# Feed-forward blocks of a two-layer decoder step by seven block products a weight slab

### Which function is being tuned?

```python
def rmsnorm(x, g):
    xf = x.astype(jnp.float32)
    y = xf * lax.rsqrt(jnp.mean(xf * xf, axis=-1, keepdims=True) + NORM_EPS)
    return (y * g.astype(jnp.float32)).astype(x.dtype)

def swiglu(h, wg, wu, wd):      # wg, wu: 1024 x 2816, wd: 2816 x 1024
    return (jax.nn.silu(h @ wg) * (h @ wu)) @ wd
...
    for l in range(DEPTH):       # DEPTH = 2
...
        xp = xp + yp
        xs = xs + ys
        xp = xp + swiglu(rmsnorm(xp, norm_ffn[l]), ffn_w_gate[l], ffn_w_up[l], ffn_w_down[l])
        xs = xs + swiglu(rmsnorm(xs, norm_ffn[l]), ffn_w_gate[l], ffn_w_up[l], ffn_w_down[l])
```

### What was edited?

A slab is taken as a two by two block matrix: its even and odd row tiles by its two halves of 128 columns. The activations are blocks too: even and odd feature tiles by the two halves of 280 rows. With four sums of weight blocks and four sums of activation blocks, seven block products of 12 matmuls (for a slab of eight row tiles) give the four blocks of the result, in the Winograd form of Strassen's scheme. VectorE makes the weight sums (weight_sum), ScalarE and GpSimd split six pieces a slab (fast_hi, fast_lo): five of 512 columns and one of 1024. VectorE combines the products as they end (u2, u4, u3, c22 and after), makes the activation sums for the normed rows (row_sums) and for the product of each gate and up pair, and splits them with ScalarE. The seven products of a slab use four banks of PSUM, and two slabs alternate over the eight. The first gate slab of each block is computed the old way. The 22 inner tiles go in three parts of 8, 8 and 6 in place of 12 and 10, and after a part's last up slab the gate slab of the next part comes ahead of the down slabs. The loops of VectorE, ScalarE, GpSimd and SyncE in the block are unrolled. The transfer of a slab waits for the six low parts of the slab two before. Several semaphores outside the blocks are merged.

The diff, cut to its core:

```diff
+FPARTS = [(0, 8), (8, 8), (16, 6)]
+
+
+def ffn_slabs():
+
+    out = [("gate", 0, KC)]
+    for k0, kc in FPARTS:
+        for i in range(k0 // 2, (k0 + kc) // 2):
+            out.append(("up", i, KC))
+            if i + 1 < FPAIRS:
+                out.append(("gate", i + 1, KC))
+        for n in range(4):
+            out.append(("down", (k0, n), kc))
+    return out
+
+
+FSLABS = ffn_slabs()
...
+NFAST = len(FAST)
+assert len(FSLABS) % 2 == 0
+
+
+Q_T1, Q_T2, Q_T3, Q_T4, Q_00, Q_01, Q_10, Q_11 = range(8)
+
+
+FREED = [1, 2, 3, 4, 6, 7]
+NPREP, NPROD, NEV = 6, 7, 7
+E_U2, E_U4, E_U3, E_C22, E_C21, E_C11, E_C12 = range(1, 8)
 
 GH, GDK, GDV = 4, 128, 256
...
+        def prep_slot(t, l, x):
+
+            first = 1 - FFN_AT[l] % 2
+            half = t[:, first if x < 4 else 1 - first, :, :].rearrange("p k n -> p (k n)")
+            if x == 4:
+                return half[:, 0:1024].rearrange("p (u n) -> p u n", u=4)
+            n = x if x < 4 else 2
+            return half[:, 512 * n:512 * n + 512].rearrange("p (u n) -> p u n", u=4)
+
+        def prep_src(l, z, x):
+
+            slot, h = (FFN_AT[l] + 1 + z) % 2, FAST[z][2] // 2
+            if x == 0:
+                return RAW[:, slot, 1:2 * h:2, 0:P]
+            if x == 4:
+                return RAW[:, slot, 0:2 * h:2, :]
+            return SUMS[:, {1: 0, 2: 1, 3: 2, 5: 3}[x], 0:P * h].rearrange("p (u n) -> p u n", u=h)
 
         def after(g):
 
-            per = 1 if g.kind == "down" else 2
-            return [(acc_free[0], g.use0 + per * g.iters), (acc_free[1], g.use1 + per * g.iters)]
...
+            def raw_free(s):
+
+                for l in range(2):
+                    z = s - 2 - FFN_AT[l] - 1
+                    if 0 <= z < NFAST:
+                        sp.wait_ge(w_lo, NPREP * (NFAST * l + z + 1))
+                        return
+                if s >= 2:
+                    sp.wait_ge(lo_done, classic(s - 2) + 1)
...
+            def fast_lo(l, z, x):
+
+                h = FAST[z][2] // 2
+                pool.wait_ge(w_hi, NPREP * (NFAST * l + z) + x + 1)
+                pool.tensor_tensor(prep_slot(WLO, l, x)[:, 0:h, :], prep_src(l, z, x), prep_slot(WHI, l, x)[:, 0:h, :].bitcast(F32), ALU.subtract).then_inc(w_lo, 1)
+
+            def ffn(l):
+
+                lo(FFN_AT[l])
+                for x in range(4):
+                    fast_lo(l, 0, x)
+                n = norm_no[f"ffn{l}"]
+                for c in range(1, KC, 2):
+                    pool.wait_ge(hhi_ready, KC * n + c + 1)
+                    pool.tensor_tensor(XL[:, Q_10:Q_11 + 1, c // 2, :], QN[:, c // 2, Q_10:Q_11 + 1, :], XH[:, Q_10:Q_11 + 1, c // 2, :].bitcast(F32), ALU.subtract).then_inc(h_lo[1], 1)
+                for q in (Q_T2, Q_T4):
+                    pool.wait_ge(ah_ready, (NUP + 4) * l + q + 1)
+                    pool.tensor_tensor(XL[:, q, :, :], QN[:, :, q, :], XH[:, q, :, :].bitcast(F32), ALU.subtract).then_inc(t_lo, 1)
+                for x in range(4, NPREP):
+                    fast_lo(l, 0, x)
+                for z in range(1, NFAST):
+                    for x in range(NPREP):
+                        fast_lo(l, z, x)
 
             def norm(name):
 
...
+            def fast_hi(l, z, x):
+
+                Z, s, h = NFAST * l + z, FFN_AT[l] + 1 + z, FAST[z][2] // 2
+                if x in (0, 4):
+                    act.wait_ge(raw_in[s % 2], 16 * (s // 2 + 1))
+                else:
+                    act.wait_ge(sums, 4 * Z + {1: 1, 2: 2, 3: 3, 5: 4}[x])
+                if z:
+                    act.wait_ge(pdone, NPROD * (Z - 1) + FREED[x])
+                else:
+                    act.wait_ge(slab_used, classic(FFN_AT[l]) + (x >= 4))
+                act.activation(prep_slot(WHI, l, x)[:, 0:h, :], prep_src(l, z, x), ACT.Copy).then_inc(w_hi, 1)
+
...
+            def ffn(l):
+
+                g, n = gemms[f"ffn{l}"], norm_no[f"ffn{l}"]
+                for x in range(4):
+                    fast_hi(l, 0, x)
+                for c in range(KC):
+                    q = Q_10 if c % 2 else Q_00
+                    act.wait_ge(ht_ready, KC * n + c + 1)
+                    act.activation(XH[:, q:q + 2, c // 2, :], QN[:, c // 2, q:q + 2, :], ACT.Copy).then_inc(hhi_ready, 1)
+                for q in (Q_T1, Q_T2, Q_T3, Q_T4):
+                    act.wait_ge(act_parts, parts_at(l) - 4 + q + 1)
+                    act.activation(XH[:, q, :, :], QN[:, :, q, :], ACT.Copy).then_inc(ah_ready, 1)
+                for j in range(2):
+                    act.wait_ge(*tile_done(g, j, 0, 0))
+                    act.activation(SG[:, 2 * j:2 * j + 2, :], halves(j), ACT.Silu).then_inc(acc_free[j], 1)
+                for x in range(4, NPREP):
+                    fast_hi(l, 0, x)
+                for z in range(NFAST):
+                    Z, bank = NFAST * l + z, 4 * ((z + 1) % 2)
+                    kind = FAST[z][0]
+                    before = FAST[z - 1][0] if z else None
+                    more = z + 1 < NFAST
+                    if before == "up" and kind == "down":
+                        act_hi(l, z - 1)
+                    act.wait_ge(pdone, NPROD * Z + 1)
+                    if Z:
+                        act.wait_ge(ev, NEV * (Z - 1) + E_C11)
+                    act.activation(UB[:, 0, :], PS[:, bank, 0:HALF], ACT.Copy).then_inc(snap, 1)
+                    if more:
+                        fast_hi(l, z + 1, 0)
+                    if before == "up" and kind != "down":
+                        act_hi(l, z - 1)
+                    if before == "down" and z - 1 >= LAST_PART:
+                        for e in range(2):
+                            fast_square(l, z - 1, e)
+                    if more:
+                        for x in range(1, 4):
+                            fast_hi(l, z + 1, x)
+                    if more:
+                        fast_hi(l, z + 1, 4)
+                    if kind == "gate":
+                        act.wait_ge(ev, NEV * Z + E_C21)
+                        act.wait_ge(act_parts, parts_at(l) + 6 * (ups_at(z) - 1) + 3)
+                        act.activation(SG[:, 2:4, :], CB[:, 2:4, :], ACT.Silu).then_inc(gated, 1)
+                    if more:
+                        fast_hi(l, z + 1, 5)
+                    if kind == "gate":
+                        act.wait_ge(ev, NEV * Z + E_C12)
+                        act.activation(SG[:, 0:2, :], CB[:, 0:2, :], ACT.Silu).then_inc(gated, 1)
+                for e in range(2):
+                    fast_square(l, NFAST - 1, e)
+                if l == 0:
+                    act.wait_ge(pdone, NPROD * NFAST)
+                    hi(gemms["oq"].slab0)
 
             out_rows("out0")
             norm("ffn0")
-            for name in ("up0a", "down0a", "up0b", "down0b"):
-                g = gemms[name]
...
+            def weight_sum(l, z, x):
+
+                if z >= NFAST:
+                    return
+                Z, s, h = NFAST * l + z, FFN_AT[l] + 1 + z, FAST[z][2] // 2
+                odd, even = RAW[:, s % 2, 1:2 * h:2, :], RAW[:, s % 2, 0:2 * h:2, :]
+                S = [SUMS[:, y, 0:P * h].rearrange("p (u n) -> p u n", u=h) for y in range(4)]
+                if x == 0:
+                    dve.wait_ge(raw_in[s % 2], 16 * (s // 2 + 1))
+                if Z:
+                    dve.wait_ge(w_lo, NPREP * (Z - 1) + (2, 3, 4, 6)[x])
+                if x == 1:
+                    dve.wait_ge(sums, 4 * Z + 1)
+                if x == 3:
+                    dve.wait_ge(sums, 4 * Z + 2)
+                a, b, op = ((odd[:, :, P:2 * P], even[:, :, P:2 * P], ALU.add), (S[0], odd[:, :, 0:P], ALU.subtract),
+                            (odd[:, :, 0:P], odd[:, :, P:2 * P], ALU.subtract), (even[:, :, 0:P], S[1], ALU.subtract))[x]
+                dve.tensor_tensor(S[x], a, b, op).then_inc(sums, 1)
+
+            def row_sums(l):
+
+                X = [QN[:, :, q, :] for q in range(8)]
+                dve.wait_ge(ht_ready, KC * (norm_no[f"ffn{l}"] + 1))
+                dve.tensor_tensor(X[Q_T1], X[Q_11], X[Q_10], ALU.subtract).then_inc(act_parts, 1)
+                dve.wait_ge(act_parts, parts_at(l) - 3)
+                dve.tensor_tensor(X[Q_T2], X[Q_01], X[Q_T1], ALU.subtract).then_inc(act_parts, 1)
+                row_lo(l, Q_T1)
+                dve.tensor_tensor(X[Q_T3], X[Q_01], X[Q_11], ALU.subtract).then_inc(act_parts, 1)
+                dve.wait_ge(act_parts, parts_at(l) - 2)
+                dve.tensor_tensor(X[Q_T4], X[Q_00], X[Q_T2], ALU.subtract).then_inc(act_parts, 1)
+                row_lo(l, Q_T3)
+
+            def row_lo(l, q):
+
+                dve.wait_ge(ah_ready, (NUP + 4) * l + q + 1)
+                dve.tensor_tensor(XL[:, q, :, :], QN[:, :, q, :], XH[:, q, :, :].bitcast(F32), ALU.subtract).then_inc(al_ready, 1)
+
...
+            def ffn(l):
+
+                g, k = gemms[f"ffn{l}"], norm_after[f"ffn{l}"]
+                row_sums(l)
+                for z in range(NFAST):
```

(236 more changed lines are left out.)

281 lines of the change are left out of this document (139 added, 142 removed).

### Where does the old version spend its time?

One profiled execution on the slowest core, in us unless ns is written; L12 is line 12 of the kernel. 1 busy time (PEld: TensorE's weight loads), 2 busy tenths in 40 slices (PEclk: granted clock), 3 DMA queues, 4 the chain that ended last, 5 costly groups with the idle time before them and its releaser, 6 DMA issues.

```text
span 1692.8 us, 28434 instructions
## 1 busy us (share of the span) xinstructions
PE 1571.4 (93%) x11984; PEld 1468.5 (87%) x11984; DVE 527.7 (31%) x1089; ACT 554.0 (33%) x746; POOL 561.3 (33%) x233
## 2 busy tenths in 40 slices
PE   6877979998999999999888899999989999999996
PEld 5846847598999999999878787789989999999996
DVE  5299755523011100102316752133331011001113
ACT  4352444533343222223353231103333332122231
POOL 4421113333433333333346530002233433433240
PEclk8989997898999999999889997658989999999998
DMA  5422140231322223222122100044213222232221
GB/s 145 139 100 99 50 176 1 76 126 50 96 78 68 89 92 100 74 71 85 60 75 75 51 26 1 1 149 137 75 50 100 74 82 80 88 99 75 71 78 53
DMA packets 116840, 136.04 MB, mean 80 GB/s; under 512 B 5848, under 2 KB 111594, under 8 KB 114705
## 3 DMA queue, kind: packets, MB, share of 16 engines
q1 hardware_dynamic: 112949, 113.91, 21.6%
q0 software_dynamic: 3456, 20.97, 3.5%
q10 hardware_dynamic: 356, 0.03, 0.0%
HBM read 127.14 MB, written 7.94 MB: 80 GB/s over the span
## 4 chain that ended last, share of the span: by engine, by line
PE 85%; DVE 7%; issue 3%; ACT 2%; POOL 1%; DMA 1%; SPq 0%; DVEq 0%; ACTq 0%; POOLq 0%
PE PS L1828 67%; PE PS L2347 2%; PE PS L2384 2%; PE PS L2095 2%; PE PS L2345 2%; DVE SC L1341 1%; DVE M L1335 1%; PE PS L2379 1%; PE PS L2363 1%; PE PS L2313 1%; PE PS L2019 1%; DVE SC L1327 1%; PE PS L1856 1%; PE PS L2035 1%; PE PS L2326 1%
## 5 line engine op out<-in xcount | busy, mean ns | idle before, releaser
L1828 PE MATMUL PS<-HHI,WHI 128*128 128x280 f32 x2304 | 643.8, 296 | 18.5 <-DVE HLO L1263 10.8
L1828 PE MATMUL PS<-HLO,WHI 128*128 128x280 f32 x2304 | 639.1, 294 | 0.0
L623 POOL TENSOR_TENSOR WLO<-RAW,WHI 128x2048 fp32r<-128x2048 f32 (+2 forms) x89 | 365.6, 4107 | 774.0 <-ACT WHI L835 586.0
L1828 PE MATMUL PS<-HHI,WLO 128*128 128x280 f32 x2304 | 487.7, 294 | 0.0
L1828 PEld LDWEIGHTS PS<-HHI,WHI 128*128 128x128 f32 x2304 | 441.6, 192 | 24.0 <-issue 14.8
L1828 PEld LDWEIGHTS PS<-HLO,WHI 128*128 128x128 f32 x2304 | 441.0, 191 | 0.0
L1828 PEld LDWEIGHTS PS<-HHI,WLO 128*128 128x128 f32 x2304 | 371.0, 191 | 0.0
L835 ACT ACTIVATE WHI<-RAW 128x2048 fp32r<-128x2048 f32 x87 | 166.1, 1910 | 148.7 <-PE PS L1828 145.8
L1828 PE MATMUL PS<-ALO,WHI 128*128 128x280 f32 x704 | 192.8, 291 | 0.0
L1828 PE MATMUL PS<-AHI,WHI 128*128 128x280 f32 x704 | 192.8, 291 | 0.0
L1603 DVE TENSOR_TENSOR AT<-PS,SG 128x560 f32<-128x560 f32 x44 | 32.6, 742 | 472.6 <-PE PS L1828 472.6
(11 more groups left out here) (328 smaller groups left out, 1648.2 us busy)
## 6 DMA issues: line engine op xcount, KB each, us to landing
RAW<-in_ffn_w_gate SPq DMA_DIRECT2D x22, 1024.0 KB, 5.3
RAW<-in_ffn_w_up SPq DMA_DIRECT2D x22, 1024.0 KB, 5.3
RAW<-in_ffn_w_down SPq DMA_DIRECT2D x16, 768.0 KB, 4.8
RAW<-in_w_in_odd SPq DMA_DIRECT2D x12, 1024.0 KB, 5.3
RAW<-in_ffn_w_down SPq DMA_DIRECT2D x16, 640.0 KB, 4.2
RAW<-in_w_in_even SPq DMA_DIRECT2D x7, 1024.0 KB, 5.2
RAW<-in_w_out_even SPq DMA_DIRECT2D x4, 1024.0 KB, 5.1
SIN<-in_state_gla SPq DMA_DIRECT2D x8, 512.0 KB, 4.0
```

The lines of the kernel that those rows point to most:

```text
L623: pool.tensor_tensor(WLO[:, par, 0:kc, :], RAW[:, par, 0:kc, :], WHI[:, par, 0:kc, :].bitcast(F32), ALU.subtract).then_inc(lo_done, 1)
L1828: ins = pe.matmul(acc[a][:, half, 0:HALF], w[:, slot, k, c0:c0 + P], x[:, k0 + k, HALF * half:HALF * half + HALF], start=first and n == 0 ...
```

### How fast was the old version?

| | before |
|---|---|
| median time of three executions | 1,686.12 us |
| span of the profiled execution | 1,692.8 us |
| TensorE matmul busy | 1,571.4 us (93%), 11,984 matmuls |
| VectorE busy | 527.7 us (31%) |
| ScalarE busy | 554.0 us (33%) |
| GpSimd busy | 561.3 us (33%) |
| share of TensorE in the chain that ended last | 85% |
| of it, matmuls of line 1828 | 67% |
| transfers | 136.04 MB, mean 80 GB/s |

### What was expected?

TensorE was taken to bound the feed-forward blocks, with the other engines' added work fitting beside it. Removing 768 matmuls gives 98 us, less 30 at the ends, so 68 us gained: 1,618 us, range 1,594 to 1,660.

### What happened to the run time?

The kernel now needs 5.6% more time.

| | before | after |
|---|---|---|
| median time | 1,690.77 us (4 executions) | 1,785.1 us (4 executions) |
| span of the profiled execution | 1,692.8 us | 1,786.9 us |
| TensorE matmul busy, matmuls | 1,571.4 us, 11,984 | 1,538.4 us, 11,216 |
| VectorE busy | 527.7 us | 1,271.7 us |
| GpSimd busy | 561.3 us | 989.9 us |

The change makes the kernel slower: the ratio is 1.0561, 95% interval 1.0514 to 1.0609. The 768 matmuls are gone, as counted, and yet TensorE's busy time fell by only 33 us, and its idle time grew from 121 to 249 us.

What follows compares the result with a forecast made beforehand.

Steps and rivals of the forecast that it cites:

- The count of matmuls removed and their price: Feed-forward slabs: 84 matmuls in place of 96, 384 fewer a layer, 768 in all at 0.128 us, 98 us saved.
- The cost of the ends: Block start about 7 us a layer, third part's first down slabs about 8 us a layer; 30 us lost in all.
- VectorE's 17 us in the 21.5 us of a gate and up pair: VectorE's weight sums, evictions, products, row sums and low parts take 17 us of a pair's 21.5, so they fit.
- GpSimd as the narrowest fit, with the slowdown on its side only: GpSimd's weight splits take 8.8 us a slab under TensorE's 10.8; 22% slower beside busy VectorE, 10.8, just level.
- The rival sentence: VectorE slows GpSimd and both exceed TensorE's time, 13 us a slab, about 1,740 us with the ends; slower given 0.06.
- TensorE keeping its clock: The 68 us gain assumed TensorE's clock unchanged; it was granted 1.00 in the plain feed-forward stretches before.

### Why was the prediction wrong?

The forecast was 1,618 us, faster by 68 us. Measured were 1,785.1 us, slower by 94 us.

The waits of TensorE, in the first layer's slabs of the new form, for VectorE's first combination of a slab, in the changed kernel and in the one whose GpSimd weight pieces are eight columns wide (us in total, times, longest):

```profile
PE PS L2563 <- DVE UB L1820: 56.8, 27, 3.8
```

```profile
PE PS L2563 <- DVE UB L1820: 1.4, 1, 1.4
```

**Main cause.** VectorE's instructions with two SBUF sources and GpSimd's weight subtractions do not run at the same time: each waits for the other's whole instruction. In the two blocks the changed kernel has VectorE busy for 859 us (its waits behind GpSimd among them) and GpSimd for 738 us, against 119 and 312 us before. VectorE's work in a feed-forward block takes 279 us when GpSimd's pieces are eight columns wide, and 429 us beside the full ones, in a block where the matmuls alone need 357 us (2,784 at 0.128 us). So VectorE became the limit, and TensorE waited for it, 57 us in the first layer's block. With GpSimd's pieces made small and all of VectorE's work in place, that wait was 1.4 us and the kernel took 1,621.21 us; with VectorE's weight sums made small and all of GpSimd's work in place it took 1,662.42 us, so GpSimd alone was not the limit, and those sums of eight columns still took up to 2.5 us each, as long as a GpSimd piece. Both kernels were timed once.

**The count of matmuls removed and their price: right.** 768 fewer at 0.128 us, 98 us. With the conflict away, the two blocks took 384.1 and 382.5 us against 420.2 and 420.1 before, 74 us less; the remaining 25 us of the 98 are what everything else in the blocks cost.

**The cost of the ends, 30 us: about right.** It was put at 7 us a layer at the start and 8 at the last part's first down slab. The wait at that down slab is 8.0 us in each layer in the changed kernel, and 6.7 with GpSimd's weight pieces small. All ends together are at most the 25 us just named, in a kernel that leaves most of GpSimd's weight work out; what is left beside the down slab, some 6 us a layer, was not broken down. The four weight sums ahead of the norm took 2.6 us and cost nothing: in the first layer TensorE's first matmul of the block came 11.6 us after its last one before the norm, in the kernel before, in the changed one and with small pieces alike.

**VectorE's 17 us in the 21.5 us of a gate and up pair: the step that failed.** All its sizes came from one row, 742 ns for 560 columns, of an instruction with a source in PSUM; half of the new instructions, with most of their time, have both in SBUF. With GpSimd's pieces small the sum holds: over three pairs in a row VectorE is busy for 48.1 us, 16.0 a pair of 21.6. In the changed kernel the same instructions take 77.5 us over three pairs, 25.8 of the 26.2 of a pair. The residual add of 560 columns went from 742 to 2,356 ns, weight sums of 512 from about 690 to between 1,192 and 1,606, while combinations with a PSUM source stayed at 438 to 450 ns.

**GpSimd as the narrowest fit, with the slowdown on its side only: half seen.** The prediction read that 512 columns took GpSimd 1,582 ns in a stretch where VectorE is busy, against 1,290 by its other sizes, and charged GpSimd with it. It did not ask what the same conflict does to VectorE. The rival sentence named the two going over TensorE's time together, at 13 us a slab and 1,740 us. The rate came out so, 13.1 us a slab (half of a pair), but with VectorE as the full engine (96% busy, GpSimd 85%). The time came out 45 us higher than that sentence had it, and some 20 us of these are its own sum: the 256 slab rows of a layer are 64 slabs of eight in both, and 2.2 us more on each puts 1,618 at about 1,760. It should have carried more than the 6% of its side.

**TensorE keeping its clock: not quite.** In each block of the changed kernel the granted clock was 0.94 against 0.99 before, where TensorE was busy for 413.5 of 420 us, and 0.97 with small GpSimd pieces. In the first layer its 2,784 matmuls and the norm's took 391 us busy, and 368 us with small pieces. So of the 79 us by which this block exceeds that run, 56 are idle time and 23 are longer busy time. Of the 23, some 16 lie in matmuls that follow the one before by 200 to 300 ns in place of 128 (202 of them against 53); the rest was not broken down. VectorE's lateness is behind the idle time by the waits; that it is behind the clock too is read from the run in which both shrink together, and was not tested apart.

**The sum closes.** The two blocks grew by 43.1 and 42.5 us. Of the 94.1 us between the two profiled spans, 8.9 lie ahead of the first block, in code whose arithmetic the change leaves alone, where this execution had a granted clock of 0.94 from 150 to 250 us and 0.74 from 250 to 350 us in place of 0.98 and 0.80. Three of the four varied kernels do not have it, and its cause is open; without it the change still costs 86 us.

Two side readings. With each GpSimd piece cut in two, same work, the kernel took 1,739.74 us; of the 51 us between the profiled spans, 31 lie within the blocks. VectorE's residual add of 560 columns fell from 2,356 to 857 ns, which fits a wait as long as the other engine's instruction, though the weight sums that read only the raw weights rose from 1,192 to 1,377 ns. With VectorE's combinations ahead of its weight sums it took 1,762.07 us: the order of a full list is the smaller matter. The two were not put together, nor were the sums or subtractions moved to forms that do not meet; what the scheme can reach in a whole kernel stays open between 1,621 and 1,740 us.

The Trainium skill's page "SBUF — State Buffer", section "SBUF: two separate sides", says that the port pair shared by VectorE and GpSimd is "an exclusive lock, not a bandwidth split", held for the whole instruction, and that VectorE's instructions with two SBUF inputs take it against a GpSimd instruction that reads SBUF. These traces agree in the times: 8 columns with both sources in SBUF took VectorE between 0.15 and 2.5 us, and 280 columns with a PSUM source kept their 0.44 us; the ports themselves no trace shows. The prediction did not use that rule.

### What carries over to other kernels?

Before work is moved from TensorE to VectorE and GpSimd together, sort VectorE's instructions by their sources: those with two SBUF sources and GpSimd's own must fit one after the other into the time of the stage, not side by side. Here that is, as an estimate for a gate and up pair, some 10 us of VectorE (16.0 us less 14 combinations of 0.44 with a PSUM source) and 17.7 us of GpSimd by its sizes in the kernel before: about 27.5 us, where TensorE needs 21.5 and 26.2 were measured. Durations read where the other engine is idle are lower bounds; look for a row where both are busy, and if one of the two is slow there, ask what the other pays. Shorter GpSimd instructions eased the wait here (31 us off the blocks), and VectorE's instructions with an operand in PSUM did not have it (0.44 us beside full pieces and beside small ones).

### What did the runs show of the hardware?

- A VectorE instruction with two SBUF sources whose turn came inside a GpSimd piece waited for its end: a 512-column sum took 2.71 us, against 0.68 us when GpSimd was idle, and ended 0.55 us after the piece did. The wait was on both sides: with GpSimd's pieces at 8 columns, 0.20 us each when free, their mean was 0.37 to 0.49 us between 500 and 700 us, and one that began beside a 0.68 us sum took 0.69 us.
- A small instruction waited too: 8 columns took VectorE 0.75 to 1.09 us on average beside full GpSimd pieces, 0.15 us at best.
- GpSimd paid too: its 512-column pieces took 1.78 us, against 1.29 us by the line through its times for 1280 and 2048 columns in the kernel before.
- ScalarE was not touched by it: its 512-column casts took 0.62 to 0.63 us between 560 and 700 us in the changed kernel, and the same with GpSimd's pieces small.
